# A gated DeltaNet scan: per-tile decay rows stored once and read back by broadcast DMA instead of made by transposes

## The chip, the core and the metric

The kernel runs on one core of a Trainium2 chip: TensorE (matmuls, PE in the profile), VectorE (DVE), ScalarE (ACT), GpSimd (POOL) and SyncE (SP, here only a queue that issues DMAs). The metric is the time of one execution on the device in microseconds. Everything is fp32.

## The reference, cut to what matters

The reference is one inference step of a two-layer decoder: layer 0 is sparse attention, layer 1 a gated DeltaNet. Both run over a prompt of 1024 rows and over 8 samples of 8 rows each. The change is in the last stage, the scan of the DeltaNet. In chunks, with `g` the log decays (negative) and 8 heads of width 128, the reference computes:

```python
gcum = jnp.cumsum(gb, axis=-1)
diff = gcum[..., :, None] - gcum[..., None, :]
decay = jnp.exp(jnp.where(incl, diff, -jnp.inf))
kk = jnp.einsum('bhid,bhjd->bhij', kb, kb)
a_mat = bb[..., :, None] * kk * jnp.where(strict, decay, 0.0)
rhs = bb[..., None] * (vb - jnp.exp(gcum)[..., None] * jnp.einsum('bhcd,bhdv->bhcv', kb, S))
u = lax.linalg.triangular_solve(eye + a_mat, rhs, left_side=True, lower=True, unit_diagonal=True)
qk = jnp.einsum('bhid,bhjd->bhij', qb, kb) * decay
o = jnp.exp(gcum)[..., None] * jnp.einsum('bhcd,bhdv->bhcv', qb, S) + jnp.einsum('bhij,bhjv->bhiv', qk, u)
glast = gcum[..., -1]
S_new = jnp.exp(glast)[..., None, None] * S + jnp.einsum(
    'bhcd,bhcv->bhdv', kb * jnp.exp(glast[..., None] - gcum)[..., None], u)
```

`diff` needs the cumulated decays of a tile once down the partitions (a column per head) and once along the free dimension, the same row on every partition. The change is about how that row gets there.

## The kernel before

The kernel is one program of several stages with a barrier between them; the scan, `dn_scan`, is the last and fills the span from 1746 us to its end at 2231.5. It runs over nine tiles of 128 rows: tile 0 holds the 64 sample rows, tiles 1 to 8 the prompt, and the state `S_p` goes from tile to tile. The work of a tile is cut into steps, and `in_turn` calls them in one fixed order, the same for every engine; each engine's block says what its part of a step is. While tile n is solved, tile n+1 is prepared. The order in the loop is: `prep` of n+1, `read_state` of n, `values` and `base` of n+1, output of n-1 (first half), `solve` of n, output of n-1 (second half), `update` of n, the levels 4, 5 and 6 of n+1 with `norm` and `gated` of n between them, `turned` of n, `norm_in` of n+2. Nothing reorders at run time: each engine executes its instructions as they stand, and counts on semaphores hold them.

The steps that the prediction speaks of:

- `norm_in` (L2660 on TensorE): k and q are transposed into PSUM, sixteen transposes; ScalarE copies k to `k_decay` (L2842) and squares (L2844), VectorE sums the squares into `ss_qk` (L2999), and GpSimd makes `r_qk` and what follows from it: L2939 adds a constant, L2940 raises to the power -0.5, five small instructions follow. With the last of them `rn_ok` is given.
- `prep`: TensorE makes R, the rows. For each head it transposes a column of cumulated decays that is broadcast along the free dimension (L2681), so that the output has the same 128 values on every partition; eight transposes in two groups of four heads. Then kk and qk (L2688). VectorE adds a mask to R twice, into `decay` and `qk_decay` (L3014, L3015, four instructions of 128x512 in all), ScalarE takes the exponentials (L2859, L2860, sixteen of 128x128) and scales `k_decay` (L2863). VectorE waits for `rn_ok`, makes `nbe` (L3018), and then per group of four heads multiplies kk into `decay` (L3024) and qk into `qk_decay` (L3027). GpSimd makes two masked products `L` (L2959).
- `read_state`: kS and qS on TensorE (L2769), `rhs` on VectorE (L3089). `values`: v is transposed (L2695, eight transposes).
- `base`: 16x16 blocks of `decay` go through DRAM (`blk_d`, four DMAs on SP and four on ScalarE's queue, then `blk_in`), are inverted on VectorE (L3060 to L3073), and come back through DRAM (`inv_d`, `blk_packed`); GpSimd and VectorE spread them to `TT` and `T` (L2586). The levels (L2723, L2739, L2745) build on these.
- output: L2825, eight matmuls of 512 columns for each half of the columns (sixteen instructions in the trace, as an fp32 matmul is two of them).

PSUM is two rings of four banks, `PA` (`ra`) and `PB` (`rb`). A list written when the program is built gives each use its bank in turn, and a claim of TensorE waits until the use four places before it in that list has been read. The list for `PA` is, per tile, k and q transposed (four), R (two), kk and qk (four), v (two), then the levels. In `PB` the first half of the output takes the bank of kS of the first heads, so it waits for VectorE's `rhs` of these.

SP's queue holds, per turn of the loop, the blocks' store and load, the load of k, q and v of tile n+2 (`qkv_t`, 1536 KB), the inverted blocks out and in, the output's store, and loads of `gz_t` and `y_t` (512 KB each). After tile 0 it also stores the sample states, 2 x 2048 KB, from `w_out_s` and `S_s`.

Of the kernel before, what the change touches and what calls it, by code (L numbers as in the profile page):

```python
# [2382 lines left out]
def dn_scan(nc, env):  # L2383
# [11 lines left out]
    with ExitStack() as ctx:  # L2395
        def sb(name, shape, dt=F32):
            return ctx.enter_context(nc.sbuf_tensor(name, shape, dt))
# [48 lines left out]
        mh16 = sb("mhalf_qk", [P, 2 * H])  # L2446
        kdm = [sb("k_masked", [P, H, P]), Y]
        PA = ctx.enter_context(nc.psum_tensor("PA", [P, 4, 512], F32))
        PB = ctx.enter_context(nc.psum_tensor("PB", [P, 4, 512], F32))
# [15 lines left out]
        s_out = env["stores"]["s_out"]  # L2465
        dch, pch = sem("dve_chain"), sem("pool_chain")

        def steps(n):
# [12 lines left out]
        for n in range(NT):  # L2481
            if n != 1:
                ua += [((what, n, r), a_dve) for what in ("kt", "qt") for r in range(2)]
            if n == 0:
                ua += [(("gc", n), a_dve), (("gs", n), a_act)]
            ua += [(("R", n, r), a_dve) for r in range(2)]
            for r in range(2):
# [103 lines left out]
        def _(sp):  # L2591
# [19 lines left out]
            def blocks_out(n):  # L2611
                sp.wait_ge(inv_ok, n)
                for w, src in ((1, XbT[:].rearrange("l i c -> l (i c)")), (0, Xb[:, 0:BS * BS])):
                    sp.dma_start(d["inv_d"][n - 1, w].rearrange("h (b i) c -> (h b) (i c)", b=NB), src).then_inc(inv_out[w], 16)
                for w in (1, 0):
                    sp.wait_ge(inv_out[w], 16 * n)
                    sp.dma_start(pk[:, w, :, :], d["inv_d"][n - 1, w].rearrange("h p c -> p h c")).then_inc(pk_in[w], 16)
            for n in range(NT):
                if n + 1 < NT:
                    blocks_in(n + 1)  # L2620
                if n + 2 < NT:

# [12 lines left out]
                if n + 2 < NT:  # L2635
                    sp.wait_ge(og_ok, n + 1)
                    load_gz(n + 2)
                if n >= 1 and n + 1 < NT:
                    sp.wait_ge(st[(n - 1) % 2], 16 * ((n - 1) // 2 + 1))
                    load_y(n + 1)  # L2640
# [8 lines left out]
        def _(pe):  # L2649
# [13 lines left out]
            def prep(n):  # L2663
                p, k = n % 2, kind(n)
                if n == 0:
# [10 lines left out]
                    pe.wait_ge(gvec_ok, 1)  # L2676
                for r in range(2):
                    ra.claim(pe, ("R", n, r))
                    for h in range(HG):
                        hh = HG * r + h  # L2680
                        ins = pe.transpose(a4(("R", n, r))[:, h, :], gcl[:, 0, n, hh:hh + 1].broadcast_to([P, P]), ident[:])  # L2681
                    ins.then_inc(fa, 1)
                for r in range(2):
# [146 lines left out]
        def _(act):  # L2830
# [15 lines left out]
            def prep(n):  # L2846
# [9 lines left out]
                for r in range(2):  # L2856
                    act.wait_ge(a_dve, ra.turn["R", n, r])
                    for h in range(HG * r, HG * r + HG):
# [128 lines left out]
        def _(dve):  # L2987
# [13 lines left out]
            def prep(n):  # L3001
                p, k = n % 2, kind(n)
                if n == 0:
                    dve.wait_ge(fa, ra.filled(("gc", n)))
                    link(dve.tensor_copy(gcl[:].rearrange("p a n h -> p (a n h)"), PA[:, ra.slot(("gc", n)), 0:2 * NT * H]))
                    dve.tensor_scalar(mgc[:], gcl[:, 0, :, :], -1.0, None, ALU.mult).then_inc(a_dve, 1)
                    dve.tensor_tensor(ngc[:], gcl[:, 1, :, :], gcl[:, 0, :, :], ALU.subtract).then_inc(gvec_ok, 1)
                if n >= 1:
                    dve.wait_ge(L_ok, lnum(n, 4))
                if n >= 2:  # L3010
                    dve.wait_ge(fa, ra.filled(("Y", n - 1, 6, 1)))
                for r in range(2):
                    dve.wait_ge(fa, ra.filled(("R", n, r)))
                    dve.tensor_tensor(dec[:, hs(r), :], a4(("R", n, r)), m1c[:, k, :].unsqueeze(1).broadcast_to([P, HG, P]), ALU.add)  # L3014
                    dve.tensor_tensor(qk[:, p, hs(r), :], a4(("R", n, r)), m2c[:, k, :].unsqueeze(1).broadcast_to([P, HG, P]), ALU.add).then_inc(a_dve, 1)  # L3015
                dve.wait_ge(ex_ok, 1)
# [286 lines left out]
```

## Time and profile before

| what | value |
| --- | --- |
| time, median of 3 runs (lowest, highest) | 2235.82 us (2233.61, 2239.86) |
| profiled execution, time of its page: the span | 2231.5 us |
| median of the runs less that span | 4.3 us |
| TensorE matmul busy | 1999.3 us, 90% |
| VectorE busy | 1379.5 us, 62% |
| ScalarE busy | 672.9 us, 30% |
| GpSimd busy | 505.2 us, 23% |
| mean granted TensorE clock | 0.948 |
| period of tiles 2 to 7 of the scan | 48.98 us |

The profile is of one execution. The page gives no other time of it than its span, from the first to the last instruction; the runs' times stand beside it, and the median is 4.3 us above the span. In the timeline a row begins with the start and the duration in us; in brackets at its end stands how long the engine was idle before, and what it was released by. A duration has the instruction's latency in it, so back-to-back instructions overlap. In the windows view each engine's busy time is followed by the number of its instructions, and the last three numbers are the granted TensorE clock (1.00 is 2.4 GHz, 0.50 is 1.2 GHz), the share of the DMA engines, and GB/s.

### The profile page before, as it was taken

The page shows a single profiled execution, that of the slowest core. Times are in us where ns is not written, and L with a number is a line of the kernel's source. Part 1 is how long each engine was busy: PE and PEld are TensorE (multiplying, and loading weights), DVE is VectorE, ACT ScalarE, POOL GpSimd, SP SyncE. Part 2 cuts the span into 40 slices and gives each one's busy share as a digit, 9 for nine tenths or more (in the row PEclk, how much of TensorE's full clock was granted, in tenths as well). Part 3 has the DMA queues.
Part 4 walks back from the last instruction along what each step waited for, and adds up shares of the span by engine and source line. Part 5 has one row for each costly group of instructions (what it writes and reads, how often), then busy time and mean ns, then how long its engine had stood idle before and what let it go on. Part 6 is the DMA issues. An engine that isn't in the chain of part 4 may idle for free. (4 is left out here: it accounts for less than half of the span.)

```text
span 2231.5 us, 25427 instructions
## 1 busy us (share of the span) xinstructions
PE 1999.3 (90%) x9331; PEld 1224.0 (55%) x9331; DVE 1379.5 (62%) x2312; ACT 672.9 (30%) x1698; POOL 505.2 (23%) x544
## 2 busy tenths in 40 slices
PE   6999999998888999797999978989997689999998
PEld 5554344443445566454444545656553687777774
DVE  2488678999678999388693222122334476666662
ACT  3447722121324233121012221212112444443431
POOL 2112100000000000011104566664402313322220
PEclk9999999999899999898999988889998799999999
DMA  4025420110422120212113334343357362232210
GB/s 132 12 78 190 140 100 24 47 47 24 171 87 73 38 85 20 78 38 76 46 44 116 116 120 125 105 122 104 102 223 278 114 196 65 66 94 69 74 46 29
DMA packets 159442, 207.34 MB, mean 93 GB/s; under 512 B 45032, under 2 KB 109120, under 8 KB 159296
## 3 DMA queue, kind: packets, MB, share of 16 engines
q1 hardware_dynamic: 136344, 152.87, 21.1%
q0 software_dynamic: 16896, 50.35, 7.1%
q10 hardware_dynamic: 6080, 2.49, 0.4%
q8 instruction: 76, 1.25, 0.2%
q14 instruction: 46, 0.38, 0.1%
HBM read 161.94 MB, written 43.74 MB: 92 GB/s over the span
## 5 line engine op out<-in xcount | busy, mean ns | idle before, releaser
L1837 PE MATMUL acc_ch<-xnT,w_ch 128*128 128x512 f32 x736 | 368.6, 652 | 5.4 <-ACT x_pad L1870 5.4
L1837 PEld LDWEIGHTS acc_ch<-xnT,w_ch 128*128 128x128 f32 x736 | 147.6, 209 | 169.0 <-issue 164.8
L857 PE MATMUL acc<-w_qg,xnT 128*128 128x512 f32 x384 | 174.1, 607 | 12.2 <-DVE sgate L1011 12.2
L1727 POOL DMA_INDIRECT kg<-in_cache_k,rowidx x128 | 129.0, 1008 | 175.4 <-DVE rowidx L1994 78.4
L1734 POOL DMA_INDIRECT home<-in_cache_v,rowidx x128 | 133.3, 1041 | 62.4 <-issue 32.9
L1052 DVE MAX8 top_v<-scores 128x8 f32<-128x4100 f32 x32 | 141.8, 4430 | 0.7
L1054 DVE FIND_INDEX8 top_i<-top_v,scores 128x8 uint32<-128x4100 f32 x32 | 141.5, 4423 | 0.0
L1056 DVE MATCH_REPLACE8 scores<-top_v,scores 128x4100 f32<-128x4100 f32 x32 | 141.2, 4414 | 0.0
L2825 PE MATMUL PB<-home,ogT_dn 128*128 128x512 f32 x288 | 129.3, 603 | 11.1 <-DVE rhs L3089 10.3
L857 PEld LDWEIGHTS acc<-w_qg,xnT 128*128 128x128 f32 x384 | 72.8, 195 | 97.5 <-issue 84.5
L1233 PE MATMUL ring<-w_out_att,ogT_blk 128*128 128x512 f32 x256 | 112.8, 599 | 4.1 <-DMA w_out_att<-in_att_w_out 2.6
L857 PE MATMUL acc<-w_kvq,xnT 128*128 128x512 f32 x256 | 111.4, 593 | 0.0
L1778 PE MATMUL ltp<-qTq,ktg 128*128 128x4 f32 x512 | 72.9, 248 | 41.1 <-ACT ktg L1893 27.3
L1953 DVE SCALAR_TENSOR_TENSOR y_ch<-th_ch,y_ch 128x1024 f32<-128x1024 f32 x24 | 29.4, 1225 | 126.8 <-ACT th_ch L1879 94.0
L113 DVE TENSOR_SCALAR_CACHE_REDUCE junk_topk_h<-key_mask,bs_cand 128x896 f32<-128x896 f32 (+1 forms) x94 | 102.2, 1125 | 1.5
L1870 ACT COPY x_pad<-acc_ch 128x512 f32<-128x512 f32 x48 | 28.0, 585 | 241.5 <-PE acc_ch L1837 198.8
L1196 PE MATMUL ring<-kT,w_kvq 128*128 128x512 f32 (+3 forms) x192 | 78.1, 520 | 24.6 <-DVE w_kvq L1331 19.0
L1893 ACT COPY ktg<-tpk 128x256 f32<-128x256 f32 x128 | 46.8, 372 | 170.7 <-PE tpk L1767 121.9
L1778 PEld LDWEIGHTS ltp<-qTq,ktg 128*128 128x128 f32 x512 | 70.7, 200 | 49.4 <-ACT ktg L1893 31.8
L2825 PEld LDWEIGHTS PB<-home,ogT_dn 128*128 128x128 f32 x288 | 54.2, 193 | 75.1 <-issue 62.0
L1945 DVE SCALAR_TENSOR_TENSOR y_ch<-x_pad,conv_w,y_ch 128x1024 f32<-128x1024 f32 x72 | 92.5, 1285 | 2.6
L1233 PEld LDWEIGHTS ring<-w_out_att,ogT_blk 128*128 128x128 f32 x256 | 48.9, 192 | 64.9 <-issue 62.8
(440 smaller groups left out, 3680.6 us busy)
## 6 DMA issues: line engine op xcount, KB each, us to landing
w_ch<-in_dn_w_in SPq DMA_DIRECT2D x24, 512.0 KB
qkv_d<-y_ch SPq DMA_DIRECT2D x24, 512.0 KB
qkv_t<-qkv_d SPq DMA_DIRECT2D x8, 1536.0 KB, 7.9
home<-in_dn_w_in SPq DMA_DIRECT2D x5, 2048.0 KB, 9.7
x<-in_x_all SPq DMA_DIRECT2D x9, 512.0 KB, 4.1
out_y_all<-y_t SPq DMA_DIRECT2D x9, 512.0 KB, 2.7
w_kvq<-in_att_w_in SPq DMA_DIRECT2D x2, 2048.0 KB, 7.8
w_qg<-in_att_w_in SPq DMA_DIRECT2D x2, 2048.0 KB
```

The lines of the kernel that those rows point to most:

```text
L113: ins = dve.tensor_scalar(junk[:, a:a + w], block(i), thr(s), 0.0, op, ALU.add, accum_out=cnt[:, s:s + 1])
L857: ins = pe.matmul(acc[rows(n), k % ACC, :], xnT[:, kk, cols(n)], w[:, kk, :], start=(kk == 0), stop=(kk == KT - 1))
L1052: link(dve.max(v, scores[:]))
L1054: dve.max_index(top_i[:, 8 * r:8 * r + 8], v, scores[:])
L1056: link(dve.match_replace(scores[:], v, scores[:], -3e38))
L1233: ins = pe.matmul(dst[:, a:a + 512], ogT[:, h, :], wo[:, h, a:a + 512], start=(h == 0), stop=(h == H - 1))
L1727: pool.indirect_dma_start(kg[:, j % KR, :], None, ck, bass.IndirectOffsetOnAxis(ap=rowidx[:, u % 2, t * QT + u // 2:t * QT + u // 2 + 1], ...
L1734: pool.indirect_dma_start(vg[:, v % VR, :], None, cv, bass.IndirectOffsetOnAxis(ap=rowidx[:, u % 2, t * QT + u // 2:t * QT + u // 2 + 1], ...
L1778: ins = pe.matmul(ltp[:, a:a + GRP], ktg[:, j % 2, g, :], qTq[:, q, g * GRP:(g + 1) * GRP], start=True, stop=True)
L1837: ins = pe.matmul(acc[:, s, :], w[:, c % WR, k, :], xT[:, k, s * 512:(s + 1) * 512], start=(k == 0), stop=(k == KT - 1))
L1945: ins = dve.scalar_tensor_tensor(out, src, tap, out, ALU.mult, ALU.add)
L2825: ins = pe.matmul(PB[:, c, :], ogT[:, h, :], wo[:, h, r * 512:(r + 1) * 512], start=(h == 0), stop=(h == H - 1))
```

## The change

The cumulated decays of all nine tiles are known at tile 0. One transpose of `gcl` (128 x 72) there gives the rows of all tiles and heads; VectorE copies them to `gc_rows` (72 x 128), and SP stores them to the DRAM tensor `gc_d` (36 KB). For tiles 2 to 8 one DMA per tile reads the tile's 1024 values and writes them to all 128 partitions (512 KB in SBUF), into one of two halves `Rb` of the tile `S_s`. That tile holds sample states until their store is done, so the first of these DMAs waits for `s_out`. VectorE's four additions of a tile then read `Rb` in SBUF instead of R in PSUM. Tiles 0 and 1 keep the transposes.

```diff
+        g_rows = sb("gc_rows", [NT * H, P])
+        Rb = keep["S_s"][:, 0:2 * H, :].rearrange("p (a h) t -> p a h t", a=2)
...
             if n == 0:
-                ua += [(("gc", n), a_dve), (("gs", n), a_act)]
-            ua += [(("R", n, r), a_dve) for r in range(2)]
+                ua += [(("gc", n), a_dve), (("gs", n), a_act), (("gT", n), a_dve)]
+            if n <= 1:
+                ua += [(("R", n, r), a_dve) for r in range(2)]
...
+            def load_rows(n):
+                sp.dma_start(Rb[:, n % 2, :, :].rearrange("p h t -> p (h t)"), d["gc_d"][n:n + 1, :].partition_broadcast(P)).then_inc(R_in[n % 2], 16)
+            sp.wait_ge(a_dve, ra.turn["gT", 0])
+            sp.dma_start(d["gc_d"].rearrange("n (h t) -> (n h) t", h=H), g_rows[:]).then_inc(g_out, 16)
             for n in range(NT):
                 if n + 1 < NT:
                     blocks_in(n + 1)
+                    if 1 <= n and n + 2 < NT:
+                        if n >= 2:
+                            sp.wait_ge(R_ok, 2 * (n - 1))
+                        load_rows(n + 2)
...
+                if n == 0:
+                    sp.wait_ge(g_out, 16)
+                    sp.wait_ge(s_out, 32)
+                    load_rows(2)
...
-                for r in range(2):
-                    ra.claim(pe, ("R", n, r))
-                    for h in range(HG):
-                        hh = HG * r + h
-                        ins = pe.transpose(a4(("R", n, r))[:, h, :], gcl[:, 0, n, hh:hh + 1].broadcast_to([P, P]), ident[:])
-                    ins.then_inc(fa, 1)
+                    c = ra.claim(pe, ("gT", n))
+                    pe.transpose(PA[0:NT * H, c, 0:P], gcl[:, 0, :, :].rearrange("p n h -> p (n h)"), ident[:]).then_inc(fa, 1)
+                if n <= 1:
+                    for r in range(2):
+                        ra.claim(pe, ("R", n, r))
...
                 for r in range(2):
-                    act.wait_ge(a_dve, ra.turn["R", n, r])
+                    if n <= 1:
+                        act.wait_ge(a_dve, ra.turn["R", n, r])
+                    else:
+                        act.wait_ge(R_ok, 2 * (n - 2) + r + 1)
...
+                    dve.wait_ge(fa, ra.filled(("gT", n)))
+                    dve.tensor_copy(g_rows[:], PA[0:NT * H, ra.slot(("gT", n)), 0:P]).then_inc(a_dve, 1)
...
                 for r in range(2):
-                    dve.wait_ge(fa, ra.filled(("R", n, r)))
-                    dve.tensor_tensor(dec[:, hs(r), :], a4(("R", n, r)), m1c[:, k, :].unsqueeze(1).broadcast_to([P, HG, P]), ALU.add)
-                    dve.tensor_tensor(qk[:, p, hs(r), :], a4(("R", n, r)), m2c[:, k, :].unsqueeze(1).broadcast_to([P, HG, P]), ALU.add).then_inc(a_dve, 1)
+                    if n <= 1:
+                        dve.wait_ge(fa, ra.filled(("R", n, r)))
+                        row, read = a4(("R", n, r)), a_dve
+                    else:
+                        dve.wait_ge(R_in[p], 16 * (n // 2))
+                        row, read = Rb[:, p, hs(r), :], R_ok
+                    dve.tensor_tensor(dec[:, hs(r), :], row, m1c[:, k, :].unsqueeze(1).broadcast_to([P, HG, P]), ALU.add)
+                    dve.tensor_tensor(qk[:, p, hs(r), :], row, m2c[:, k, :].unsqueeze(1).broadcast_to([P, HG, P]), ALU.add).then_inc(read, 1)
```

How the instructions stand on TensorE in the preparation of tile 2, before (`ident,gcl` are the transposes of R, `S_p,qkv_t` is kS and qS, `home,ogT_dn` the output of the tile before):

```order
1047 L2816 MATMUL PB<-ident,o_t 128x128 x8
1048 L2660 MATMUL PA<-ident,qkv_t 128x128 x16
1049 L2681 MATMUL PA<-ident,gcl 128x128 x8
1050 L2688 MATMUL PA<-qkv_t 128x128 x16
1051 L2769 MATMUL PB<-S_p,qkv_t 128x128 x16
```

and the same place in the changed program:

```order
1046 L2757 MATMUL PA<-Y,T 64x64 x8
1047 L2836 MATMUL PB<-ident,o_t 128x128 x8
1048 L2677 MATMUL PA<-ident,qkv_t 128x128 x16
1049 L2708 MATMUL PA<-qkv_t 128x128 x16
1050 L2789 MATMUL PB<-S_p,qkv_t 128x128 x16
```

The eight transposes of R are gone, and kk and qk follow the transposes of k and q directly; the same holds in tiles 3 to 8.

On SP, from the store of the sample states on, before:

```order
218 L2632 DMA out_S_s<-S_s 128x32x128
219 L2596 DMA gz_t<-z_d 128x1024
220 L2582 DMA blk_d<-decay 16x8x16 x4
221 L2609 DMA blk_in<-blk_d 64x256
222 L2593 DMA qkv_t<-qkv_d 128x24x128
223 L2614 DMA inv_d<-blk_inv_t 64x256
```

and in the changed program (`S_s<-gc_d` is the broadcast of a tile's rows):

```order
219 L2645 DMA out_S_s<-S_s 128x32x128
220 L2601 DMA gz_t<-z_d 128x1024
221 L2624 DMA S_s<-gc_d 128x1024
222 L2587 DMA blk_d<-decay 16x8x16 x4
223 L2614 DMA blk_in<-blk_d 64x256
224 L2624 DMA S_s<-gc_d 128x1024
225 L2598 DMA qkv_t<-qkv_d 128x24x128
226 L2619 DMA inv_d<-blk_inv_t 64x256
```

The first broadcast, for tile 2, stands behind `gz_t` and waits for the store of `S_s`; the one for tile 3, and then one per tile, stands between the blocks' load and the load of k, q and v.

On VectorE the instructions keep their order, and the additions of tiles 2 to 8 have another source. Before, and then in the changed program:

```order
1134 L3014 TENSOR_TENSOR decay<-PA,m1c 128x512
1135 L3015 TENSOR_TENSOR qk_decay<-PA,m2c 128x512
1136 L3014 TENSOR_TENSOR decay<-PA,m1c 128x512
1137 L3015 TENSOR_TENSOR qk_decay<-PA,m2c 128x512
1138 L3018 SCALAR_TENSOR_TENSOR nbe<-exps,beta_rr 128x8
```

```order
1135 L3044 TENSOR_TENSOR decay<-S_s,m1c 128x512
1136 L3045 TENSOR_TENSOR qk_decay<-S_s,m2c 128x512
1137 L3044 TENSOR_TENSOR decay<-S_s,m1c 128x512
1138 L3045 TENSOR_TENSOR qk_decay<-S_s,m2c 128x512
1139 L3048 SCALAR_TENSOR_TENSOR nbe<-exps,beta_rr 128x8
```

Both operands of the additions, the rows and the mask, are now in SBUF.

## Rows read from the trace of the kernel before

**Rows 1.** Windows, tiles 2 to 7: busy time of each engine, then clock, DMA, GB/s.

```profile
1835.20:2129.08 293.88, 271.96 (x1873) 215.41 (x1872) 196.22 (x493) 125.92 (x342) 81.62 (x84) 1.00 0.28 76
```

**Rows 2.** The chain that ended last, around tile 3's preparation: start us, us, what.

```profile
1891.97 2.94 POOL r_qk L2940
...
1896.59 1.01 DVE decay L3024 x4
...
1898.23 1.12 DVE decay L3024 x4
```

**Rows 3.** Timeline of TensorE, same place: start us, us, what, idle before and releaser.

```profile
1889.34 0.65 PE L2681 MATMUL PA<-ident,gcl 128*128 128x128 f32 x4 [0.83 <-DVE ss_qk L2999]
...
1890.99 4.15 PE L2688 MATMUL PA<-qkv_t 128*128 128x128 f32 x32
...
1898.55 1.04 PE L2695 MATMUL PA<-ident,qkv_t 128*128 128x128 f32 x8
...
1901.04 7.13 PE L2825 MATMUL PB<-home,ogT_dn 128*128 128x512 f32 x16 [1.45 <-DVE rhs L3089]
```

**Rows 4.** Timeline of VectorE, GpSimd and ScalarE, same place.

```profile
1891.45 0.68 DVE L3014 TENSOR_TENSOR decay<-PA,m1c 128x512 f32<-128x512 f32 x1
...
1896.49 0.17 DVE L3018 SCALAR_TENSOR_TENSOR nbe<-exps,beta_rr 128x8 f32<-128x8 f32 x1 [2.57 <-POOL r_qq L2945]
...
1891.62 0.26 POOL L2939 TENSOR_SCALAR ss_qk<-ss_qk 128x16 f32<-128x16 f32 x1 [9.36 <-DVE ss_qk L2999]
...
1897.16 0.38 ACT L2860 ACTIVATE qk_decay<-qk_decay,minus_gc 128x128 f32<-128x128 f32 x1
```

**Rows 5.** Timeline and line 3033: VectorE and GpSimd instructions beside each other.

```profile
5.79 0.56 POOL L286 TENSOR_TENSOR rsx<-msx,mhalf 128x1 f32<-128x1 f32 x1
...
32.51 1.28 DVE L456 SCALAR_TENSOR_TENSOR x<-x,rsx,gx 128x1024 f32<-128x1024 f32 x1
...
32.53 1.66 POOL L286 TENSOR_TENSOR rsx<-msx,mhalf 128x1 f32<-128x1 f32 x1
...
L3033 DVE TENSOR_TENSOR T<-ident,L x2: 679/1746/2814, 1763.1 to 1765.9; 128x512 f32<-128x512 f32 x2
...
301.18 2.00 POOL L778 TENSOR_TENSOR rsh<-msh,mhalf_h 64x10 f32<-64x10 f32 x1
...
302.02 0.16 DVE L131 SCALAR_TENSOR_TENSOR bs_cand<-bs_cand,bs_rej 128x2 int32<-128x2 int32 x1
```

**Rows 6.** SP's timeline; DMA issues (KB, us to landing); a window; GpSimd, TensorE.

```profile
1824.17 5.68 SPq L2632 DMA_DIRECT2D out_S_s<-S_s  x1
...
out_S_s<-S_s SPq DMA_DIRECT2D x1, 2048.0 KB, 16.3
...
dn_ahead<-in_dn_norm SPq DMA_DIRECT2D x1, 512.0 KB, 5.2
...
gz_t<-z_d SPq DMA_DIRECT2D x8, 512.0 KB, 3.6
...
1911.00:1913.00 2.00, 2.00 (x6) 0.95 (x5) 1.44 (x3) 0.00 (x0) 0.00 (x0) 1.00 0.00 0
...
1916.17 2.35 POOL L2586 TENSOR_TENSOR TT<-blk_packed,b 128x1024 f32<-128x1024 f32 x1 [12.02 <-DMA blk_packed<-inv_d]
...
1920.23 1.95 PE L2723 MATMUL PA<-TT,L 128*128 128x128 f32 x16
```

**Rows 7.** Timeline of TensorE in tile 0, and windows with its clock.

```profile
1758.41 1.26 PE L2695 MATMUL PA<-ident,qkv_t 128*128 128x128 f32 x8 [0.26 <-DVE decay L3024]
...
1763.25 1.09 PE L2703 MATMUL PA<-ident,L 128*128 128x128 f32 x4 [3.59 <-POOL L L2959]
...
1760.00:1770.00 10.00, 6.44 (x35) 6.07 (x36) 8.06 (x12) 7.29 (x22) 7.00 (x3) 0.66 0.00 0
...
1800.00:1808.00 8.00, 5.49 (x34) 5.52 (x35) 7.61 (x19) 5.00 (x13) 0.00 (x0) 0.79 1.09 362
...
2212.00:2214.00 2.00, 2.00 (x3) 0.77 (x3) 0.00 (x0) 0.00 (x0) 0.00 (x0) 0.50 0.68 195
```

More of the change, by code:

```diff
@@ L2466, in dn_scan @@
         dch, pch = sem("dve_chain"), sem("pool_chain")
+        g_out, R_ok = sem("g_out"), sem("R_ok")
+        R_in = [sem("R_in0"), sem("R_in1")]
         def steps(n):
@@ L2676, in prep @@
                     pe.wait_ge(gvec_ok, 1)
-                for r in range(2):
-                    ra.claim(pe, ("R", n, r))
-                    for h in range(HG):
-                        hh = HG * r + h
-                        ins = pe.transpose(a4(("R", n, r))[:, h, :], gcl[:, 0, n, hh:hh + 1].broadcast_to([P, P]), ident[:])
-                    ins.then_inc(fa, 1)
+                    c = ra.claim(pe, ("gT", n))
[3 more added lines that the diff above has]
+                        ra.claim(pe, ("R", n, r))
+                        for h in range(HG):
+                            hh = HG * r + h
+                            ins = pe.transpose(a4(("R", n, r))[:, h, :], gcl[:, 0, n, hh:hh + 1].broadcast_to([P, P]), ident[:])
+                        ins.then_inc(fa, 1)
                 for r in range(2):
@@ L3285 @@
                "y1_d": (ROWS, DM), "z_d": (ROWS, DM), "qkv_d": (3 * H, P, ROWS),
-               "blk_d": (NB, H, P, 16), "inv_d": (NB, 2, H, P, 16)}
+               "gc_d": (NT, H * P), "blk_d": (NB, H, P, 16), "inv_d": (NB, 2, H, P, 16)}
     outs = {"k_all": (ROWS, G * HD), "v_all": (ROWS, G * HD), "ik_all": (ROWS, ID), "y_all": (ROWS, DM),
```

## The prediction

> **What bounds the kernel now.** I read first where the removed work stands, then the chain of waits there, then each engine in time, and last what in the trace resembles the new work. Tiles 2 to 7 follow each other in an exact period: the view by windows shows 293.88 us for six of them, 48.98 each, with the granted clock at 1.00 (2.4 GHz) throughout [rows 1]. TensorE is busy for 271.96 of these, so the reader expects that fewer matmuls shorten the period. The chain says otherwise. Take tile 3's preparation, around 1890 us. The chain goes over GpSimd's power instruction (1891.97, 2.94 us), then VectorE's `decay` of the first four heads (1896.59), `qk_decay`, `decay` of the last four (1898.23), `rhs`, and TensorE's output matmuls [rows 2]. The transposes of line 2681 are not in it. TensorE begins them at 1889.34, with a wait for VectorE between their two halves; kk/qk begin at 1890.99, kS/qS follow, the eight transposes of v start at 1898.55, and then TensorE idles 1.45 us for `rhs` before it can start L2825 at 1901.04 [rows 3]. The 1.65 us from 1889.34 to 1890.99 that the change takes from TensorE are therefore returned as idle time in front of 1901.04. VectorE too has slack: its four additions run from 1891.45 to 1893.92 and it then waits 2.57 us for GpSimd; ScalarE's sixteen exponentials end at 1897.54 [rows 4], 0.7 us before `decay` of the last heads starts at 1898.23.
>
> **The change part by part.** All starts below are in tile 3's frame unless said otherwise.
>
> *Removed, tiles 2 to 8:* seven times eight transposes. Off the chain, gain 0. It would be at most 7 x 1.65 = 11.6 us if TensorE set the end of this stretch.
>
> *Tile 0:* one transpose more in front of R and one copy of 72 rows on VectorE, while R is being made. R comes one transpose later; L2681 stood at about 0.1 us per transpose back to back (0.65 us for four, 0.27 of it latency, an estimate from [rows 3]). Cost 0.1 us. The store of 36 KB has VectorE's copy alone in front of it, and its readers come 90 us later.
>
> *DMA of tiles 3 to 8:* 512 KB ahead of the 1536 KB of qkv on SP. The nearest row is a broadcast of the same form (128 x 1024 from one row): 5.2 us to landing behind other loads [rows 6]. The DMA engines are at 0 from 1911 to 1913, between the end of the qkv load and the blocks' stores [rows 6], so an added transfer of about 2 us fills that hole and no more. If it took 4 us, `TT` would come late; GpSimd makes it 1916.17 to 1918.52 and TensorE asks at 1920.23, 1.7 us later, which covers it [rows 6]. Cost 0, bound 1 us per tile.
>
> *Tile 2's rows:* they are loaded into the state's store buffer, so SP waits for its store. That was issued at 1824.17 and took 16.3 us to land: 1840.5 [rows 6]. A broadcast then needs between 3.6 us (gz's 512 KB) and 5.2 [rows 6]; I take 4.6, so 1845.1. VectorE would start its additions one period before 1891.45, at 1842.47 [rows 4]: 2.6 us late. ScalarE's exponentials move by the same; their slack is 0.7 at the end, so `decay` of the last heads comes about 2 us late. Cost 2.1 us once (1.2 to 3).
>
> *The additions' source moves from PSUM to SBUF.* Before, each had one SBUF operand (the mask); now it has two, and they run just when GpSimd's chain does. What that does is shown elsewhere in this trace: a VectorE instruction with two SBUF tensors ran 32.51 to 33.79, and a power instruction of GpSimd issued at 32.53 took 1.66 us instead of 0.56, ending 0.40 after VectorE's [rows 5]. The other way round, `T` (identity and L, both SBUF) took up to 2.81 us instead of 0.68 beside GpSimd's L product [rows 5]. So GpSimd's L2939 (1891.62) waits for the first addition, until about 1892.2; L2940, issued 0.1 later, waits for the second, until about 1892.8, and ends 2.78 later at 1895.6 instead of 1894.9. The small ones, `nbe`, both `decay`, `rhs` and L2825 shift with it: 0.7 us. Bounds: 0 if such a wait doesn't occur here, and 2.1 if GpSimd gets in only after all four additions (1891.88 becomes 1894.0). I take 0.7, as GpSimd mostly got in at the next boundary. Six tiles (tile 2's additions come when the power instruction is well under way): 4.2 us.
>
> The Trainium skill (SBUF — State Buffer, section "SBUF: two separate sides") has the shared port pair as an exclusive lock, held for the full instruction; the two long waits of [rows 5] agree. By this rule the power instruction would in turn keep additions three and four out for all its 2.9 us, which is the third rival. Here the trace speaks against it: a VectorE instruction with two SBUF tensors took 0.16 us at 302.02, in the middle of a power instruction of 2.00 us from 301.18 [rows 5].
>
> *The clock.* TensorE now has kk/qk from 1889.34 and is through kS/qS at about 1896.9 instead of 1898.55 (the 7.56 us of both groups, moved up by 1.65). The transposes of v can't follow at once: they take the PSUM slots of kk and qk, which VectorE frees with `decay` and `qk_decay` of the first heads, now about 1898.4 and 1899.0. Then comes nothing until L2825 at 1901.7. That is 4.8 us with eight transposes in them. The trace has just this once: from 1758.41 eight transposes of v, then nothing until 1763.25, and in the stretch 1760 to 1770 the mean clock is 0.66, so 6.8 us at 1.2 GHz [rows 7]. Behind another pause, at the end of tile 0, the stretch 1800 to 1808 has 0.79, 3.4 us at 1.2 GHz [rows 7]. The gap of today (1.45 us) leaves it at 1.00 in every tile. At 1.2 GHz three output matmuls start in 2 us [rows 7], against sixteen in 7.13 at 2.4 GHz [rows 3]: time at the lower clock over work is half lost. 3.4 us cost up to 1.7, 6.8 up to 3.4, less what lies over the gap. I take 1.7 in six of the seven tiles: 10.2 us (bounds 0 and 2.5 x 7).
>
> *Sum:* 0.1 + 2.1 + 4.2 + 10.2 = 16.6 us on the span of 2231.5, so 2248.1; the median of the three runs, 2235.8, lies 4.3 above that span, and so I put the time at 2252.4.
>
> **Rivals.**
> 1. *The clock holds*: the v transposes in the gap are enough. For it: the current gap never lowers it. Against: the stretch from 1758.41. Then 6.4 us: 2242.2.
> 2. *The port costs nothing, the clock falls*: the additions are short, and the row at 302.02 has no wait. The gap is 4.1 us; 0.1 + 2.1 + 5.5 x 1.7 = 11.6: 2247.4.
> 3. *The power instruction keeps VectorE out*, as GpSimd's L product did with `T` [rows 5]: additions three and four follow it at 1895.6, exponentials of the last heads end near 1899.3, the small GpSimd instructions alternate with additions, and `decay` comes 1.9 late. 0.1 + 2.5 + 6 x 1.9 + 7 x 2.1 = 28.7: 2264.5.
> 4. *Neither port nor clock*: only tile 0 and tile 2, 2.2: 2238.0, no change that can be told.
> 5. *Faster*: TensorE's own work sets the start of L2825, because `rhs` comes earlier once the additions read SBUF and nothing competes. Its place is the idle of 1.45 us in [rows 3], and it decides if that wait shrinks to under 0.2. 7 x 1.65 gives 2224.2. Against it: the chain has GpSimd's power instruction, which starts when the norms are summed, whatever the source of the rows is.
>
> **How the numbers follow.** Forecast 0.56, rival 1 0.10, rival 2 0.17, rival 3 0.08, rival 4 0.06, rival 5 0.03. A measurement of this kernel can tell about 0.3%, 6.7 us, from no change. Slower by more: forecast, 2, 3 and half of 1, 0.86. Within: rival 4 and half of 1, 0.11. Faster: 0.03. The range for 8 in 10 leaves out rivals 4 and 5 and part of 1 below and part of 3 above: 2241 to 2265; the forecast's own is 2246 to 2260.
>
> **What would show each step.** In tiles 3 to 8 GpSimd's first two instructions, the sum and the power, take about 0.55 and 3.3 us, their waits for the port included, instead of 0.26 and 2.94; VectorE's wait before `nbe` stays near 3. Tile 2: VectorE idle about 2.6 us before its first addition, released by a DMA. TensorE idle in front of the v transposes, and 2 us or more before L2825, still released by `rhs`. Granted clock at 0.5 for 3 us or more at most tiles' start of L2825; period near 51.4 us. If the period is 48.98, steps port and clock are both wrong; if it is 49.7 with clock 1.00, the clock step is. A wait of GpSimd's `TT` on its DMA that reaches TensorE would refute the DMA step.

## The result and the profile after

The changed kernel is slower: 2254.5 us (2247.2 to 2261.2, six runs) against 2235.6 beside it, ratio 1.0074, 95% interval 1.0049 to 1.0100. By the ratio that is 16.5 us (the two medians lie 18.9 apart); the sum of the prediction said 16.6.

The profiled execution took 2261.2 us with a span of 2259.2. The scan, from tile 0's first transposes to the end, grew from 485.4 to 502.0 us, which is 16.6; the other 11 us of this execution lie in front of it (its scan starts at 1757.2 instead of 1746.1), where nothing was changed.

First the page and the windows over tiles 3 to 7 (busy us of TensorE, weight loads, VectorE, ScalarE, GpSimd with their counts; then clock, share of the DMA engines, GB/s):

```profile
PE 2014.5 (89%) x9276; PEld 1229.1 (54%) x9276; DVE 1380.5 (61%) x2313; ACT 672.4 (30%) x1698; POOL 509.0 (23%) x544
...
1901.07:2156.92 255.85, 229.54 (x1523) 178.65 (x1522) 163.67 (x411) 104.93 (x285) 71.05 (x70) 0.97 0.30 80
...
1915.80:1919.20 3.40, 3.07 (x4) 1.51 (x5) 1.31 (x6) 2.81 (x12) 3.40 (x2) 0.50 0.23 36
```

A tile takes 255.85 / 5 = 51.17 us instead of 48.98 [rows 1], and TensorE is busy for 45.9 us of it (229.54 / 5) instead of 45.3 [rows 1], although eight transposes a tile are gone. The second window shows why: right where the output starts, the granted clock is 0.50. Of the 15.2 us by which the page's total for TensorE grew (2014.5 against 1999.3), only 5.0 lie in the scan; the other 10.2 lie in front of it.

Next the output's line and what TensorE waited for over five tiles, before and then after (in the waits: us in total, times, longest).

```profile
L2825 PE MATMUL PB<-home,ogT_dn 128*128 128x512 f32 x160 | 70.8, 595 | 7.3 <-DVE rhs L3089 7.3
...
PE PA L2681 <- DVE ss_qk L2999: 6.1, 10, 0.8
```

```profile
L2845 PE MATMUL PB<-home,ogT_dn 128*128 128x512 f32 x160 | 78.6, 649 | 10.0 <-DVE rhs L3119 10.0
...
PE PB L2845 <- DVE rhs L3119: 10.0, 5, 2.0
PE PA L2715 <- DVE decay L3054: 7.5, 5, 1.5
PE PA L2708 <- DVE ss_qk L3022: 4.1, 5, 0.8
```

The same 160 matmuls take 7.8 us more in five tiles, 1.56 a tile: the clock. In front of them TensorE waits 2.0 us instead of 1.45, and 1.5 us in front of the transposes of v, where it had waited for nothing: the removed transposes came back as idle time, and more of it.

The timelines of TensorE, VectorE and GpSimd in tile 3's preparation answer [rows 3, 4]:

```profile
1903.81 3.99 PE L2708 MATMUL PA<-qkv_t 128*128 128x128 f32 x32 [0.83 <-DVE ss_qk L3022]
...
1912.87 1.25 PE L2715 MATMUL PA<-ident,qkv_t 128*128 128x128 f32 x8 [1.49 <-DVE decay L3054]
1916.13 8.65 PE L2845 MATMUL PB<-home,ogT_dn 128*128 128x512 f32 x16 [2.01 <-DVE rhs L3119]
...
1905.91 0.68 DVE L3044 TENSOR_TENSOR decay<-S_s,m1c 128x512 f32<-128x512 f32 x1
...
1907.12 0.70 DVE L3044 TENSOR_TENSOR decay<-S_s,m1c 128x512 f32<-128x512 f32 x1
1907.74 0.68 DVE L3045 TENSOR_TENSOR qk_decay<-S_s,m2c 128x512 f32<-128x512 f32 x1
1911.58 0.17 DVE L3048 SCALAR_TENSOR_TENSOR nbe<-exps,beta_rr 128x8 f32<-128x8 f32 x1 [3.15 <-POOL r_qq L2968]
...
1906.08 0.63 POOL L2962 TENSOR_SCALAR ss_qk<-ss_qk 128x16 f32<-128x16 f32 x1 [9.36 <-DVE ss_qk L3022]
1906.80 3.19 POOL L2963 TENSOR_TENSOR r_qk<-ss_qk,mhalf_qk 128x16 f32<-128x16 f32 x1
```

GpSimd's sum takes 0.63 instead of 0.26 us and the power instruction 3.19 instead of 2.94, beside additions of VectorE that read SBUF and take what they took before. VectorE then waits 3.15 us instead of 2.57. From the start of R, whose place kk has now, to the output's it is 12.32 us (1903.81 to 1916.13) instead of 11.70 (1889.34 to 1901.04): 0.62 a tile for the port. With 1.56 for the clock that is 2.18, and the period grew by 2.19.

### The profile page after: what moved, and what is told of

The parts are those of the page before. It is cut to its first block and busy times, and to the rows that moved or that the text cites. A ratio compares the mean times of both kernels' runs of the same rounds, so it can differ in the third digit from the quotient of the medians.

```text
span 2259.2 us, 25327 instructions
## 1 busy us (share of the span) xinstructions
PE 2014.5 (89%) x9276; PEld 1229.1 (54%) x9276; DVE 1380.5 (61%) x2313; ACT 672.4 (30%) x1698; POOL 509.0 (23%) x544
## 5 line engine op out<-in xcount | busy, mean ns | idle before, releaser
L2845 PE MATMUL PB<-home,ogT_dn 128*128 128x512 f32 x288 | 139.9, 643 | 15.3 <-DVE rhs L3119 14.6
```

What stands on the lines that cost most here:

```text
L2845: ins = pe.matmul(PB[:, c, :], ogT[:, h, :], wo[:, h, r * 512:(r + 1) * 512], start=(h == 0), stop=(h == H - 1))
```

## The experiments

No edit touches anything in front of the scan, yet the profiled scans began between 1739.5 and 1757.2 us. So an execution's time says little about single microseconds; the periods of the tiles say more: where the clock does the same in each tile they repeat within 0.1 us, and within 0.5 us in the kernels that put the output first. This is what the fourteen profiles gave; the scan is the span less the start of tile 0's first transposes. The ratio is to the kernel before, timed in the same session.

| kernel | a tile from 3 to 7, us | clock | scan, us | ratio (95%) |
| --- | --- | --- | --- | --- |
| before | 48.98 | 1.00 | 485.4 | |
| changed | 51.17 | 0.97 | 502.0 | 1.0074 (1.0049 to 1.0100) |
| changed, once more | 51.24 | 0.97 | 501.6 | 1.0082 (1.0058 to 1.0106) |
| before + transfers | 48.96 | 1.00 | 488.0 | 1.0010 (0.9982 to 1.0038) |
| changed + filler | 49.60 | 1.00 | 491.9 | 1.0037 (1.0009 to 1.0064) |
| changed + early additions | 51.9, then 49.0 or 50.7 | 0.93, then 1.00 or 0.97 | 501.6 | 1.0079 (1.0051 to 1.0107) |
| changed + both | 48.98 | 1.00 | 492.6 | 1.0041 (1.0024 to 1.0057) |
| changed, transposes kept | 51.3, last 49.6 | 0.97, 1.00 | 498.5 | 1.0091 (1.0056 to 1.0127) |
| before + 0.56 us on GpSimd | 51.26 | 0.97 | 501.8 | 1.0059 (1.0029 to 1.0089) |
| before, brr first | 48.42 | 1.00 | 480.4 | 0.9979 (0.9946 to 1.0011) |
| before, output first | 47.98 | 1.00 | 480.4 | 0.9975 (0.9953 to 0.9996) |
| before, both of these | 47.96 | 1.00 | 477.9 | 0.9973 (0.9953 to 0.9993) |
| changed, output first, early | 46.5 to 49.0 | 1.00 to 0.97 | 481.8 | 1.0011 (0.9984 to 1.0037) |
| changed, three edits | 46.54 | 1.00 | 477.4 | 0.9942 (0.9919 to 0.9965) |

**The transfers alone.** Before, with the store and the broadcasts, whose rows are not used:

```diff
+            sp.dma_start(d["gc_d"].rearrange("n (h t) -> (n h) t", h=H), g_rows[:]).then_inc(g_out, 16)
...
+                        load_rows(n + 2)
...
+                    if n >= 2:
+                        dve.wait_ge(R_in[p], 16 * (n // 2))
+                    row, read = a4(("R", n, r)), a_dve
```

> The kernel before with the store and the seven broadcasts of 512 KB of the change added, whose rows nobody uses: the eight transposes a tile stay, VectorE adds from PSUM as before (it only waits for the broadcast to land). My theory: the added traffic costs nothing, 2234 to 2238 us, period 48.98. Rival, the traffic is what costs (the broadcasts take engines of the DMA from the store of S and from qkv_t and inv_d): a good part of the 17 us shows, 2240 to 2253.

```profile
1886.30:2131.10 244.80, 226.83 (x1562) 179.52 (x1561) 163.42 (x411) 104.80 (x285) 67.98 (x70) 1.00 0.31 84
```

DMA share rises from 0.28 to 0.31 and the period stays (48.96). Traffic costs nothing from tile 3 on, though TensorE waited once for `TT`, 0.3 us. The median, 2240.7 us, came out above the 2238 that I had given as the most. The ratio can't tell it from no change: its interval leaves room for no more than 8.5 us. The scan shows 2.6, of which 1.4 are tile 2's, which waits for its late rows, and 1.2 lie ahead of tile 2.

**The filler.** The changed kernel, with more transposes in the gap:

```diff
-                    for h in range(HG):
-                        ins = pe.transpose(a4(("vt", n, r))[:, h, :], qkv[n % 2][:, 2 * H + HG * r + h, :], ident[:])
+                    for again in range(3 if n >= 2 and r == 1 else 1):
+                        for h in range(HG):
+                            ins = pe.transpose(a4(("vt", n, r))[:, h, :], qkv[n % 2][:, 2 * H + HG * r + h, :], ident[:])
```

> The changed kernel with one edit: in tiles 2 to 8 the transposes of v for the last four heads are done three times over the same bank (the same values), eight more than needed, so TensorE has about as much to do in front of the output as it had with the eight transposes of the decays. My theory, clock by TensorE's idle time: the clock holds at the first half of the output (mean granted clock 1.00 over tiles 2 to 7), L2845's first half is near 7.1 us again, and the port's 0.6 us a tile stays: period of a tile near 49.6 us, time 2238 to 2243 us. Rival, only the port and the later decays matter: no gain over the changed kernel, near 2253. Rival, the store and the broadcasts cost (memory traffic): no gain either, near 2253.

```profile
1882.50:2130.50 248.00, 226.32 (x1563) 179.86 (x1562) 163.65 (x411) 104.93 (x285) 71.13 (x70) 1.00 0.31 83
...
PE PA L2716 <- DVE decay L3055: 7.5, 5, 1.5
PE PB L2846 <- DVE rhs L3120: 5.7, 5, 1.1
```

A tile takes 49.60 us, as expected, with the clock at 1.00. Eight useless transposes make the kernel faster by 1.57 us a tile. The first wait is still there (1.5); the second went from 2.0 to 1.1, and the clock held in each tile. What is left over the kernel before, 0.62, is the port.

**The early additions.** The changed kernel, with its four additions and their waits put into `add_rows`, which `norm_in` calls for tiles 2 to 8:

```diff
             def norm_in(n):
                 p = n % 2
+                if n >= 2:
+                    add_rows(n)
             def prep(n):
...
-                    dve.tensor_tensor(dec[:, hs(r), :], row, m1c[:, k, :].unsqueeze(1).broadcast_to([P, HG, P]), ALU.add)
-                    dve.tensor_tensor(qk[:, p, hs(r), :], row, m2c[:, k, :].unsqueeze(1).broadcast_to([P, HG, P]), ALU.add).then_inc(read, 1)
+                if n <= 1:
+                    add_rows(n)
```

> The changed kernel with the four additions of a tile (rows to masks) moved ahead of the sums of norm_in on VectorE, for tiles 2 to 8, so that they no longer run beside GpSimd's sum and power instruction. My theory: GpSimd's power instruction goes back to 2.94 us and its sum to 0.26, the wait before the product of norms and beta shrinks by 0.6 us a tile, the clock falls as in the changed kernel (1.5 us a tile): period 50.5, time near 2249 us. Rival, the clock alone is what the change costs, and the port hides beside it: no difference, 2253. Rival, the clock falls because the row sums take GpSimd longer: it holds here, and the time is near 2236.

The power instruction over the nine tiles (ns, least/median/most), then windows of tiles 4 to 7, then the output in tiles 4 and 5 (the window cuts these two rows off, so their durations are not whole; a whole half of the output takes 7.13 us where the clock holds and 8.83 where it falls), then VectorE in tile 2:

```profile
L2963 POOL TENSOR_TENSOR r_qk<-ss_qk,mhalf_qk x9: 2924/2925/2938, 1754.3 to 2153.3; 128x16 f32<-128x16 f32 x9
...
1948.60:1997.60 49.00, 44.45 (x306) 35.11 (x305) 32.63 (x84) 20.85 (x58) 13.59 (x14) 1.00 0.32 84
1997.60:2048.30 50.70, 45.92 (x307) 35.64 (x306) 32.63 (x84) 20.84 (x57) 13.58 (x14) 0.97 0.30 81
2048.30:2098.90 50.60, 45.82 (x306) 35.53 (x305) 32.52 (x83) 20.82 (x57) 13.57 (x14) 0.97 0.29 81
2098.90:2147.90 49.00, 44.22 (x306) 35.04 (x305) 32.63 (x84) 20.85 (x58) 13.60 (x14) 1.00 0.31 84
...
1963.06 5.42 PE L2845 MATMUL PB<-home,ogT_dn 128*128 128x512 f32 x12 [2.01 <-DVE rhs L3126]
...
2012.03 4.54 PE L2845 MATMUL PB<-home,ogT_dn 128*128 128x512 f32 x6 [2.00 <-DVE rhs L3126]
...
1847.84 0.69 DVE L3027 TENSOR_TENSOR decay<-S_s,m1c 128x512 f32<-128x512 f32 x1 [6.67 <-DMA S_s<-gc_d]
```

The port's cost is gone: 2.93 us again, and where the clock holds a tile takes 48.97. Where it falls a tile takes 1.7 more. It fell in two of these four tiles, and also in tiles 3 (51.9 us, mean clock 0.93) and 8, though TensorE's wait was 2.0 us in all six. So I was wrong to expect the fall in each tile. The expected 2249 came out as 2252.5 for a reason of the experiment's own: the additions of tile 2 now stand ahead of the sums, which kk waits for, and the rows are late. VectorE waits 6.67 us, and the tile takes 55.7.

**Both.** Filler and early additions together:

> Both cures on the changed kernel: the four additions ahead of the sums of norm_in, and the transposes of v for the last four heads done three times over (same values). From the two runs with one cure each: 49.60 us a tile with the filler alone (clock held in all of tiles 2 to 7, port 0.62 left) and 48.97 in those tiles of the other in which the clock held. My theory, port and clock are all there is and they add: the period is 48.97 in every tile from 4 on, clock 1.00, but tile 2's rows now hold up the sums (4.5 us once): time near 2240. Rival, the eight more transposes cost their own 0.13 us each once the port's wait is gone: period about 50. Rival, something else of the change costs too: period above 49.2 with the clock at 1.00.

```profile
1900.00:2144.90 244.90, 225.28 (x1562) 179.38 (x1561) 163.10 (x412) 104.32 (x285) 68.02 (x70) 1.00 0.31 84
```

48.98, as before, in each tile from 3 on: port and clock are all that the change costs there. Tile 2 alone took 56.4, so the time was 2246.8 and not 2240. I had counted its late rows at 4.5 us. They made TensorE wait 8.07 us for the sums where it waits 1.2 in the other tiles, and behind that wait the granted clock was 0.50 for 5 us, which I had not counted.

**The transposes kept.** The changed kernel with the eight transposes a tile still made, and their result not read (their place in the list for `PA` and VectorE's wait for them come back too):

```diff
-                if n <= 1:
+                if True:
                     for r in range(2):
                         ra.claim(pe, ("R", n, r))
```

> The changed kernel with the eight transposes a tile of the kernel before kept on TensorE, whose result nobody reads: VectorE adds from SBUF as in the changed kernel. It differs from the kernel before by the transfers and by where the additions read. My theory: the clock holds (1.00), the port costs 0.6 us a tile, period near 49.6, time 2238 to 2243 us. Rival, the clock falls because VectorE's wait lengthened TensorE's later gap, not because the transposes are gone: the clock falls here too, near 2252. Rival, reading SBUF costs nothing and only the missing transposes count: 2235 to 2237.

```profile
1888.80:2094.00 205.20, 188.29 (x1251) 146.06 (x1250) 130.95 (x329) 83.95 (x228) 56.86 (x56) 0.97 0.30 80
2094.00:2143.60 49.60, 45.38 (x315) 35.89 (x313) 32.74 (x83) 20.99 (x57) 14.22 (x14) 1.00 0.31 83
...
PE PB L2844 <- DVE rhs L3115: 10.0, 5, 2.0
```

My theory missed here. The transposes are all there, and the clock falls in four of five tiles (51.3 us); only the fifth shows the 49.6 that I expected of all. The port's 0.6 us lengthen TensorE's wait ahead of the output from 1.45 to 2.0. If that is enough, the clock's fall has not one cause but two, and the next kernel takes the second by itself.

**A delay of 0.56 us on GpSimd**, in the kernel before, with nothing of the change in it:

```diff
-                pool.tensor_tensor(br[:, p, :], beta[:, n, :], rqk[:, p, H:], ALU.mult)
+                for again in range(3 if n >= 2 else 1):
+                    link(pool.tensor_tensor(br[:, p, :], beta[:, n, :], rqk[:, p, H:], ALU.mult))
```

> The kernel before with one edit: from tile 2 on GpSimd does its product of beta and the norms (0.20 us, 0.28 from start to start) three times instead of once, so that what VectorE waits for comes 0.56 us later, as beside the port. No transpose is missing and nothing reads SBUF instead of PSUM. My theory, a later release lengthens TensorE's wait ahead of the output from 1.45 to 2.0 us, and with that wait the clock can fall even with the eight transposes there, as it did in the run that kept them: period 49.55 in tiles where it holds and 51.2 where it falls, and it falls in some of them; time 2240 to 2254. Rival, the transposes alone decide on the clock: it holds in all tiles, 49.55 throughout, 2239 to 2241. Rival, the wait is not on the path: 48.98, 2236.

```profile
1892.40:2148.70 256.30, 235.29 (x1563) 182.34 (x1562) 163.41 (x411) 104.95 (x285) 69.98 (x80) 0.97 0.26 70
...
PE PB L2825 <- DVE rhs L3090: 10.0, 5, 2.0
...
L2825 PE MATMUL PB<-home,ogT_dn 128*128 128x512 f32 x160 | 79.3, 654 | 10.0 <-DVE rhs L3090 10.0
```

Two instructions of 0.20 us on an engine that is busy 23% of the time cost 2.28 us a tile: the clock falls in each of the five, and the whole scan takes 501.8 us, as with the change. It fell in tiles 2 and 8 too. This is the shortest account of the loss: GpSimd's result comes half a microsecond late, TensorE's wait reaches 2.0 us, and the lowered clock makes four times the delay of it. The rival that the transposes alone decide on the clock is refuted.

**brr first.** Before, with the product that VectorE needs (`brr`, in the trace `beta_rr`) ahead of the three others on GpSimd, and `rn_ok` given with it:

```diff
+                pool.tensor_tensor(brr[:, p, :], br[:, p, :], rqk[:, p, H:], ALU.mult).then_inc(rn_ok, 1)
                 link(pool.tensor_scalar(rq[:, p, :], rqk[:, p, 0:H], HD ** -0.5, None, ALU.mult))
-                link(pool.tensor_tensor(brr[:, p, :], br[:, p, :], rqk[:, p, H:], ALU.mult))
                 link(pool.tensor_tensor(rqq[:, p, :], rq[:, p, :], rq[:, p, :], ALU.mult))
-                pool.tensor_scalar(rqq[:, p, :], rqq[:, p, :], 1.0 / HD, None, ALU.mult).then_inc(rn_ok, 1)
+                link(pool.tensor_scalar(rqq[:, p, :], rqq[:, p, :], 1.0 / HD, None, ALU.mult))
```

> The kernel before with one edit on GpSimd: the product that VectorE waits for (brr) is finished ahead of the two that only later work needs. It asks whether the wait in front of the product of norms and beta sets the period, as the prediction's sum assumes for the port. My theory, it does: VectorE's wait of about 2.5 us shrinks by the two instructions moved (some 0.16 to 0.2 us each), the period falls by 0.3 to 0.6 us a tile, time 2231 to 2234, the clock holds. Rival, another chain (the inverse of the blocks through its DMAs) is as late: the period stays 48.98.

```profile
1890.70:2132.80 242.10, 226.72 (x1563) 179.57 (x1562) 164.05 (x411) 104.94 (x286) 68.06 (x70) 1.00 0.28 74
...
PE PB L2825 <- DVE rhs L3089: 4.4, 5, 0.9
...
DVE nbe L3018 <- POOL beta_rr L2942: 8.2, 5, 1.6
```

VectorE's wait falls from 2.57 to 1.6, TensorE's from 1.45 to 0.9, the period by 0.56. So this chain sets the period in both directions. In time it is 0.2%, which the runs can't tell from nothing.

**Output first.** Before, with the first half of the output ahead of the products with S, and its bank in the list for `PB` moved to match:

```diff
+                if n >= 1:
+                    output(n - 1, 0)
...
-                if n >= 1:
-                    output(n - 1, 0)
```

> The kernel before with the first half of the output of tile n-1 (16 matmuls, 7.1 us) moved ahead of the products with the state S of tile n, so that it stands where TensorE waits for the masks. It asks whether TensorE's two waits of 1.5 us are worth anything. My theory: they are, since TensorE has no other wait of that size in a tile: the waits ahead of the transposes of v and of the output go, one of 1 to 2 us ahead of L2780 comes in their place, the period falls by 0.5 to 1.6 us a tile, time 2225 to 2232. Rival, the inverse of the blocks (VectorE and its DMAs) is then late: TensorE waits there instead, period 48.98 or above. Rival, the clock falls in the new wait: 1.5 us a tile more, 2245.

```profile
1891.10:2131.00 239.90, 225.61 (x1563) 179.64 (x1562) 164.45 (x411) 104.31 (x286) 67.94 (x70) 1.00 0.28 75
...
PE PA L2723 <- POOL TT L2586: 7.1, 5, 1.5
```

The wait for `rhs` is gone and none came ahead of L2780; 1.0 us a tile is gained, and now TensorE waits for `TT`, the inverted blocks. The first rival had this wait, but not the gain. The time, 2233.3 us, is 0.25% below before and just outside the 2225 to 2232 that I had expected.

**Both of these on the kernel before:**

> The kernel before with the two edits that helped it apart (0.6 us and 1.0 us a tile): output first and brr first. My theory: TensorE's total in a tile is 1.04 us above that of the changed kernel, so the period is 47.4 to 47.9 and the time 2228 to 2233. Rival, the two edits overlap wholly, both shorten the same wait: 47.9, 2232 to 2234. If this one is as fast as the changed kernel with its three edits, the eight transposes were worth nothing on TensorE.

```profile
1888.60:2128.40 239.80, 225.52 (x1562) 179.55 (x1561) 164.95 (x411) 104.31 (x285) 67.95 (x70) 1.00 0.28 75
```

47.96 against 47.98: the number is the rival's, but its reason, that both edits shorten the same wait, is not what the trace shows. The chain that ended last no longer goes over GpSimd's power instruction. In tile 5 it goes over TensorE: the transposes of R (from 1988.10), kk and qk, the output (1992.84) and kS/qS, then `rhs` (2002.43), and only behind it VectorE inverts the blocks (from 2003.55) that `TT` is made of. So the transposes of R are now on the chain, and `brr` is not.

**Output first and early additions on the changed kernel:**

> The changed kernel with that same move of the output, and with the four additions ahead of the sums of norm_in. TensorE has 1.04 us less to do in a tile than in the kernel before (eight transposes). My theory: no port wait (additions early), no two waits of TensorE ahead of the output, so the period is that of the same move on the kernel before less up to 1 us, 47.0 to 48.5, if the clock holds; time 2222 to 2236, with 4.5 us lost once at tile 2. Rival, the clock falls at the wait ahead of L2800: 2240 to 2250. Rival, the inverse of the blocks bounds both: the same period in both.

```profile
1904.40:1950.90 46.50, 43.59 (x306) 35.02 (x305) 32.91 (x84) 20.73 (x57) 13.60 (x14) 1.00 0.32 88
...
1950.90:1999.90 49.00, 44.95 (x307) 36.37 (x305) 34.08 (x84) 20.74 (x58) 13.58 (x14) 0.97 0.31 84
```

With the waits ahead of the output gone a tile does get shorter, down to 46.5 us. But tile 2 took 56.5, and in tile 4, behind a wait of 2.67 us for `TT`, the clock fell. In time: nothing that can be told from no change (0.9984 to 1.0037).

**Three edits.** That kernel with the additions early only from tile 3 on, and brr first:

```diff
-                if n >= 2:
+                if n >= 3:
                     add_rows(n)
```

> The changed kernel with three edits: the four additions ahead of the sums of norm_in from tile 3 on (tile 2's stay where they were, so that its late rows hold up less), the first half of the output of tile n-1 ahead of the products with S, and brr finished ahead of the two products on GpSimd that VectorE doesn't wait for. My theory: with output first and the additions early from tile 2 on a tile took 46.5 to 47.0 us and tile 2 lost 7.5 once; here the 7.5 stay away but for 1 to 2: time 2222 to 2230, below both kernels. Rival, tile 2's loss is not that of its rows: it stays, near 2236. Rival, the clock falls in the wait ahead of L2800 in more tiles: 2235 to 2242.

```profile
1903.00:2135.70 232.70, 217.86 (x1522) 175.00 (x1520) 164.43 (x410) 103.68 (x285) 67.96 (x70) 1.00 0.32 88
...
1849.90:1903.00 53.10, 46.72 (x307) 38.07 (x306) 34.66 (x84) 20.77 (x58) 14.22 (x14) 0.94 0.31 87
...
1885.57 3.75 PE L2743 MATMUL PA<-TT,L 128*128 128x128 f32 x16 [5.37 <-POOL TT L2591]
```

2226.0 us, ratio 0.9942 (0.9919 to 0.9965): faster than before and than the changed kernel. A tile takes 46.54 us, 1.42 less than the kernel before gets from output and `brr` first without the change. So the change is worth something where the eight transposes lie on the chain. How much of the 1.42 is theirs is not shown, as the early additions are in this kernel alone; its own chain goes over GpSimd again. Tile 2 went otherwise than I wrote. It still takes 53.0, 6.5 more than the others: its additions no longer hold up kk, but they stand behind the sums, wait 1.98 us for their rows and so hold up the blocks, and TensorE waits 5.37 us for `TT`, with the clock at 0.50 behind it. Over the whole scan little is left of the 1.42 a tile: 477.4 us against 477.9 for the kernel before with the same two moves, and the intervals of the two ratios overlap. The profiled execution is one of the two slowest of twelve (2236.7), as its scan starts 11 us later than that of before; its scan is 8.0 us shorter.

**The changed kernel once more:**

> The changed kernel itself once more, beside the two below. It asks what a tile of the scan takes in another execution, since the profile so far was of the slowest of six. All theories: a period of 51.1 to 51.2 us if the clock falls in each tile, between 49.6 and 51.2 on the mean if it falls in some; median 2248 to 2258.

```profile
1898.90:2155.10 256.20, 229.96 (x1523) 178.68 (x1522) 163.60 (x411) 104.82 (x285) 70.94 (x70) 0.97 0.30 80
```

The same pattern in another execution: 51.24 a tile.

## Why the prediction was right, and where it was not

The time (2252.4 for 2254.5) and the two mechanisms, a delay on GpSimd and a lowered clock, came out; the terms did less well than their sum, and the reason given for the clock was incomplete.

- *Removed transposes, gain 0:* right. They came back as idle time; in the kernel with three edits they are worth something, at most 1.4 us a tile.
- *Tile 0, 0.1:* can't be seen. From tile 0's start to tile 2's it was 93.0 and 90.9 us in two executions of the changed kernel, 91.5 before; in the first the clock fell once more. The prediction had no term for such a difference.
- *DMA, 0:* right. `qkv_t` landed in 9.7 us instead of 7.9, the broadcast in 5.0, and no wait of TensorE is for `TT`; with the transfers alone the period is 48.96.
- *Tile 2's rows, 2.1 by late rows:* the term was mis-sized. The rows below are VectorE's and GpSimd's in tile 2.

```profile
1856.06 0.69 DVE L3044 TENSOR_TENSOR decay<-S_s,m1c 128x512 f32<-128x512 f32 x1 [0.97 <-PE PA L2708]
...
1862.28 1.13 DVE L3054 SCALAR_TENSOR_TENSOR decay<-PA,beta_rr,decay 128x128 f32<-128x128 f32 x4 [0.40 <-ACT qk_decay L2883]
...
1855.53 2.93 POOL L2963 TENSOR_TENSOR r_qk<-ss_qk,mhalf_qk 128x16 f32<-128x16 f32 x1
```

The load was issued at 1850.72 and took 5.2 us, so the additions began 0.97 late and not 2.6 (the row names TensorE as the releaser, but the additions wait for nothing of kk; it is the load that had just landed). From kk's start to the output's it was 12.19 us against 11.70: 0.5. The step that failed was the start of tile 2, put one period before tile 3's: the clock had fallen to 0.50 from 1837.3 to 1840.5, in the levels of tile 1, the tile came later, and the store had its time. In the second execution, without that fall, the additions waited 2.05 us for the load and tile 2 took 52.2 us, 3.2 more than before: 1.7 for the clock (8.83 us for half the output instead of 7.13) and 1.6 beside it. So between 0.5 and 1.6.

- *Port, 0.7 in six tiles:* 0.62 in six, and by the mechanism given: GpSimd's two instructions, 0.37 and 0.25 longer. VectorE was not kept out (third rival): its third and fourth additions ran inside the power instruction in 0.70 and 0.68 us. Tile 2 shows the same more sharply: the power instruction had begun at 1855.53 when the first addition started at 1856.06, all four ran inside it at their usual length, and it took 2.93 us as before. GpSimd paid where it started while an addition ran, and not where it had started first. The Trainium skill (SBUF — State Buffer, section "SBUF: two separate sides") calls the shared port pair an exclusive lock, which the instruction that starts first holds for its whole length. GpSimd's two longer instructions agree with it. But by the same rule the power instruction would have kept out the additions that came after it; these rows disagree, and the measurement decides: it is GpSimd alone that pays here.
- *Clock, 1.7 in six of seven tiles:* 1.56, and 1.6 in the second execution, in seven of seven in both. It was the largest term and had the right size. But its reason was half of the truth. The prediction laid it to the transposes that no longer fill TensorE's time, and let the port's delay only widen that gap. The runs show that such a delay does it too, without a transpose missing (0.56 us on GpSimd: all tiles; transposes kept: four of five), and that the missing transposes do it without the port's delay, though only in some tiles (early additions: four of six, where the second rival had 5.5 of seven).
- *Median less span, 4.3:* the profiled execution of the changed kernel took 2.0 us above its span. The 4.3 was that much and the luck of which execution was profiled: the profiled span, 2259.2, is 11.1 above the 2248.1 of the sum, all of it ahead of the scan.

The sum by what was measured in the first execution: 1.5 in tiles 0 and 1, 0.5 for tile 2's rows, 6 x 0.62 = 3.7 for the port, 7 x 1.56 = 10.9 for the clock, 16.6 together, against 16.6 (profile), 16.2 (second profile) and 16.5 (ratio). The prediction had 0.1, 2.1, 4.2 and 10.2. So the close agreement of the two sums is luck: late rows and port were put 2.1 us too high, the clock and tiles 0 and 1 as much too low.

## What to carry to other kernels

Work taken from an engine that waits later on is not time saved, and on TensorE it can cost: here a wait grown from 1.45 to 2.0 us lowered the clock for what came behind it, 1.6 us for 0.6. Before taking matmuls out, put other ready matmuls into the wait they leave (here the output of the tile before), then take them out; in that order a tile got shorter here, 46.5 against 48.0 us, though the late rows of one tile took nearly all of that gain back. And an operand moved from PSUM to SBUF can be paid for by another engine, here by GpSimd on the critical chain.

## What the runs showed of the hardware that was not expected

- The same wait lowers the clock in one tile and not in the next. TensorE waited 2.0 us ahead of the output in tiles 3 to 8 of the kernel with early additions; the clock held in 4 and 7 and fell in 3, 5, 6 and 8. At 1.45 us (before) or below (0.9; 1.5 and 1.1 with a filler between) it never fell in tiles 3 to 7, and at 2.0 it fell in four of five (transposes kept) or in all (the delay). With the output first, waits of 2.03 and 2.05 us for `TT` left it at 1.00, and one of 2.67 did not. What decides between tiles with the same wait stays open.
- Of four additions of 0.7 us reading SBUF twice, beside GpSimd's sum and power instruction, VectorE lost nothing, and GpSimd lost 0.37 us on an instruction of 0.26 and 0.25 on one of 2.94. With the power instruction already running (tile 2) nobody lost anything.
- What lies ahead of the scan varied by 17.7 us between executions (starts from 1739.5 to 1757.2) with the same instructions, more than the whole effect under study. In two of them TensorE was busy there for 1559.1 (before) and 1569.3 us (changed).
